# Half of the down projections of four feed-forward sublayers as seven block products

## The diff under test

Three blocks of each feed-forward sublayer (those that start at chunks 6, 10 and 14) get their down projection as seven block products for eight. The hidden features of a block are a 2x2 matrix of blocks A (half of the tokens by two chunks each), the weights one of blocks B (two chunks by half of the output). The products use sums S1 to S4 of A blocks, made by VectorE behind the up products (`mix_sum`), and sums T1 to T4 of B blocks (`mix_sums`), made by VectorE with the running value kept in PSUM banks 4 and 5, where ScalarE has put B12. Each product is added to `y` as soon as it stands (`mix_out`); products that share an output go on in the same bank. A block takes two groups of four weight loads where it took one: B12, B21, B11 and the place of T2, then T1, T3, B22 and T4. B12 of the first group is not split. The diff, cut:

```diff
+MIXED = (6, 10, 14)
...
+                if c0 in MIXED:
+                    MIX_NO[len(SLOT)] = len(MIX_NO)
+                    AUX.add(len(SLOT))
+                    turn = group([("mix", b, c0, w) for w in ("B12", "B21", "B11", "T2")])
+                    MIX_NO[len(SLOT)] = len(MIX_NO)
+                    turn = group([("mix", b, c0, w) for w in ("T1", "T3", "B22", "T4")])
+                    continue
...
-    TASKS += ([("sums", _u)] if _u in SUM_NO else []) + [("split", _u)]
+    TASKS += ([("sums", _u)] if _u in SUM_NO else [("mix_sums", _u)] if _u in MIX_NO else [])
+    TASKS += [("split", _u)] if _u not in AUX else []
+SPLITS = [sum(_i not in AUX for _i in range(_u + 1)) for _u in range(UNITS)]
...
+MIXES = (("A12", "B21", (0, 1, 2), True, 0, 0), ("A11", "B11", (0, 1, 2), True, 0, 0),
+         ("S2", "T2", (0, 1, 2), False, 0, 1), ("S1", "T1", (3, 6, 7), True, 3, 1),
+         ("S3", "T3", (0, 1, 2), False, 3, 1), ("S4", "B22", (3, 6, 7), False, 0, 1),
+         ("A22", "T4", (0, 1, 2), False, 3, 0))
+MIX_SUMS_BEHIND = {(0, 0): (1,), (0, 1): (2,), (0, 2): (3,), (1, 0): (4,), (2, 0): (5,)}
+MIX_BLOCKS = ("A21", "A12", "A11", "A22")
...
-                first = max([i for i in SUM_NO if i <= u], default=-9)
-
-                need = range(u, u + 4) if kind == "sums" else (() if u < first + 4 else (u,))
+                first = max([i for i in (*SUM_NO, *MIX_NO) if i <= u], default=-9)
+                need = range(u, u + 4) if kind in ("sums", "mix_sums") else (() if u < first + 4 else (u,))
                 if any(before(i) is not None and (before(i) not in self.free_at or self.clock < self.free_at[before(i)]
                                                   + (ahead if LOADED[i] else 0.0)) for i in need):
                     break
             self.add(0.0, kind, u)
+            if kind == "mix_sums" and u in AUX:
+                self.free(u, "mix", MIX_NO[u] + 1)
...
+    def mixes(b, n):
+        c0 = FFN_BLOCKS[n][0]
+        for i, (_, w, *_) in enumerate(MIXES):
+            u = UNIT["mix", b, c0, w]
+            for t in range(3):
+                d = len(s.d)
+                s.d[b, n, i, t] = d
+                s.weights(until=u)
+                s.add(1.37, "mix", b, n, i, t, d)
+                if t == 2:
+                    s.free(u, "out", d + 1)
+                for part in MIX_SUMS_BEHIND.get((i, t), ()):
+                    s.add(0, "mix_sum", b, c0 + 2, part)
+                s.weights()
...
+                    if mixed(c):
+                        for part in range(4) if c == c0 else (0,):
+                            s.add(0, "mix_sum", b, c, part)
+                if mixed(c0):
+                    mixes(b, n)
+                elif n < len(FFN_BLOCKS) - 1:
...
+        mix_bytes = 2 * 2 * HALF * 4
+        mix_at = {"A11": spot["hid"], "A12": spot["hid"] + mix_bytes, "A22": spot["hid"] + 2 * mix_bytes,
+                  "S1": spot["hid"] + 3 * mix_bytes, "S2": spot["g_pre"]}
+        mix = {n: over(f"mix_{n}", [P, 2, 2, HALF], at, F32R) for n, at in mix_at.items()}
+        raw_mix = {n: over(f"raw_mix_{n}", [P, 2, 2, HALF], at) for n, at in mix_at.items()}
+        mix["S3"], mix["S4"] = mix["A11"], mix["A12"]
+        raw_s3 = over("raw_s3", [P, 2, HALF], spot["rope"])
+        raw_s4 = [over("raw_s4", [P, HALF], spot["g_pre"] + mix_bytes), r_sum]
...
+        def mix_place():
+            return ps[:, 4:6, :].rearrange("p a n -> p (a n)")
...
+                    of = mix_group(u)
+                    if of in AUX and u == of + 2:
+                        pool.wait_ge(mix_w, 7 * (MIX_NO[of] // 2) + 1)
+                    elif of is not None and of not in AUX and u == of + 2:
+                        pool.wait_ge(mix_w, 7 * (MIX_NO[of] // 2) + 6)
...
+            def mix_product(b, n, i, t, d):
+                c0 = FFN_BLOCKS[n][0]
+                no, p = mix_no(b, c0), work.pairs[b, c0 + 2, 1] // 2
+                a, w, banks, first, _, _ = MIXES[i]
+                u = UNIT["mix", b, c0, w]
+                if t == 0:
+                    pe.wait_ge(w_split, SPLITS[u])
+                    if a[0] == "A":
+                        pe.wait_ge(pair_done, work.lows[p] + {"A12": 1, "A11": 2, "A22": 3}[a])
+                    else:
+                        pe.wait_ge(mix_lo, 7 * no + {"S2": 3, "S1": 4, "S4": 6, "S3": 7}[a])
+                before_ = {1: 0, 2: 1, 4: 2, 5: 3, 6: 4}.get(i)
+                if before_ is not None:
+                    pe.wait_ge(y_done, work.d[b, n, before_, t] + 1)
+                for e in range(2):
+                    mm = mm3(ps[:, banks[t], :], [mix[a][:, j, e, toks(t)] for j in range(2)], unit(u, e * WIDE, WIDE),
+                             first and e == 0, e == 1, chained=i > 0)
...
-                s, n, first = SLOT[u], unit_columns(u), sum_group(u)
-                if first is None or u == first:
+                s, n, first, of = SLOT[u], unit_columns(u), sum_group(u), mix_group(u)
+                if of in AUX and u == of + 3:
+                    act.wait_ge(mix_w, 7 * (MIX_NO[of] // 2) + 2)
+                elif of is not None and of not in AUX and u != of + 2:
+                    act.wait_ge(mix_w, 7 * (MIX_NO[of] // 2) + {0: 5, 1: 3, 3: 7}[u - of])
+                elif first is None or u == first:
...
+                        if not mixed(c):
+                            to = hid[:, 0, hid_chunk(c) + chunk, cols(half)]
+                        elif o > 0:
+                            to = mix[MIX_BLOCKS[o]][:, 0, hid_chunk(c) // 2, :]
+                            if o > 1:
+                                act.wait_ge(mix_raw, 10 * mix_no(b, c) + 5 * (hid_chunk(c) // 2) + o - 1)
+                        else:
+                            return
+                        act.activation(to, ps[:, PAIR_BANKS[1][i % 3], 0:HALF], ACT.Copy).then_inc(pair_hi, 1)
...
+            def mix_sums(u):
+                b12 = u if u in AUX else u + 1
+                act.wait_ge(w_loaded[SLOT[b12]], 16 * LOADS[b12])
+                b, c0 = next((at[1], at[2]) for at, i in UNIT.items() if i == u)
+                n = FFN_BLOCKS.index((c0, 4))
+                if u not in AUX:
+                    act.wait_ge(mix_w, 7 * (MIX_NO[u] // 2) + 2)
+                elif FFN_BLOCKS[n - 1][0] in MIXED:
+                    act.wait_ge(mix_w, 7 * (MIX_NO[u] // 2))
+                else:
+                    act.wait_ge(y_done, work.d[b, n - 1, TILES - 1, 1] + 1)
+                act.activation(mix_place(), w_stage[:, SLOT[b12], :], ACT.Copy).then_inc(mix_copied, 1)
+            def mix_sum(b, c, part):
+                no, e = mix_no(b, c), hid_chunk(c) // 2
+                if part == 0:
+                    act.wait_ge(mix_raw, 10 * no + 5 * e + 2)
+                    act.activation(mix["S2"][:, 0, e, :], gates[3], ACT.Copy).then_inc(mix_hi, 1)
+                    act.wait_ge(mix_raw, 10 * no + 5 * e + 3)
+                    act.activation(mix["S1"][:, 0, e, :], ps[:, 7, 0:HALF], ACT.Copy).then_inc(mix_hi, 1)
+                elif part > 3:
+                    n = FFN_BLOCKS.index((block_start(c), 4))
+                    act.wait_ge(out_full, work.d[b, n, part - 4, 2] + 1)
+                    act.wait_ge(mix_raw, 10 * no + 10)
+                    if part == 4:
+                        for e in range(2):
+                            act.activation(mix["S4"][:, 0, e, :], raw_s4[e][:, :], ACT.Copy).then_inc(mix_hi, 1)
+                    else:
+                        act.activation(mix["S3"][:, 0], raw_s3[:, :, :], ACT.Copy).then_inc(mix_hi, 1)
...
+            def mixed_low(b, c, o):
+                no, e = work.pairs[b, c, 1] // 2, hid_chunk(c) // 2
+                block = mix[MIX_BLOCKS[o]]
+                dve.wait_ge(pair_hi, work.lows[no] + o)
+                dve.tensor_tensor(block[:, 1, e, :], ps[:, PAIR_BANKS[1][(4, 5, 6)[o - 1] % 3], 0:HALF],
+                                  block[:, 0, e, :].bitcast(F32), ALU.subtract).then_inc(pair_done, 1)
...
+                    if g and mixed(c):
+                        if o in (1, 2):
+                            mixed_low(b, c, o)
+                    elif g:
                         _, _, chunk, half = PAIR_OUT[o]
                         at_ = hid_chunk(c) + chunk
-                        dve.wait_ge(pair_hi, 4 * no + o + 1)
+                        dve.wait_ge(pair_hi, work.lows[no] + o + 1)
                         dve.tensor_tensor(hid[:, 1, at_, cols(half)], out_of(o), hid[:, 0, at_, cols(half)].bitcast(F32),
                                           ALU.subtract).then_inc(pair_done, 1)
...
                 elif i == 5:
                     summed(out_of(2), u_sum)
                     times_gate(2)
+                    if g and mixed(c):
+                        e = hid_chunk(c) // 2
+                        dve.wait_ge(pair_prod, 4 * no + 3)
+                        dve.tensor_tensor(raw_s3[:, e, :], out_of(2), gates[0], ALU.subtract).then_inc(mix_raw, 1)
...
```

(145 more changed lines are left out.)

21 lines of the change are left out of this document (9 added, 12 removed).

## The computation

```python
D_MODEL, D_FF = 1024, 2816

def swiglu(x, w_gate, w_up, w_down):
    return (jax.nn.silu(x @ w_gate) * (x @ w_up)) @ w_down

def encoder_layer(x, ffn1, mix_pre_g, mixer_fn, mixer_params, mix_post_g, ffn2):
    pre1, wg1, wu1, wd1, post1 = ffn1
    x = x + FFN_RESIDUAL_WEIGHT * rms_norm(swiglu(rms_norm(x, pre1), wg1, wu1, wd1), post1)
    ...
```

## Baseline

| what | value |
| --- | --- |
| measured, three runs | 2707.0 us median (2706.85 to 2708.75) |
| span of the profiled execution | 2705.6 us |
| TensorE matmul busy | 2659.2 us, 98% |
| VectorE busy | 1400.8 us, 52% |
| ScalarE busy | 951.9 us, 35% |
| GpSimd busy | 1575.1 us, 58% |
| DMA | 211.01 MB, mean 78 GB/s |
| granted TensorE clock | 0.998 of full speed |

### Its profile

The page is one execution under the profiler, slowest core; times in us unless marked ns, Lnnn a source line. Parts: engine busy times, 40 slices in busy tenths (PEclk is TensorE's granted clock), DMA queues, the critical chain, the costliest instruction groups (busy, mean ns, idle before and its releaser), DMA issues.

```text
span 2705.6 us, 36753 instructions
## 1 busy us (share of the span) xinstructions
PE 2659.2 (98%) x14476; PEld 2477.3 (92%) x14476; DVE 1400.8 (52%) x2546; ACT 951.9 (35%) x1580; POOL 1575.1 (58%) x852
## 2 busy tenths in 40 slices
PE   8999999999999999999999999999999999999998
PEld 8899999899879899999899999998899798999998
DVE  5643333679866543333764333337766576433335
ACT  4232332444343232232432322244344342323323
POOL 2576866768443585686536865684211325767665
PEclk9999999999999999999999999999999999999999
DMA  3222221323313121222321221241001222222213
GB/s 134 78 71 65 77 83 58 109 96 99 120 55 115 59 77 55 70 78 78 133 86 63 78 78 55 71 140 68 11 23 32 71 85 72 71 71 77 80 55 125
DMA packets 61946, 211.01 MB, mean 78 GB/s; under 512 B 8016, under 2 KB 11600, under 8 KB 61776
## 3 DMA queue, kind: packets, MB, share of 16 engines
q1 hardware_dynamic: 54384, 185.95, 20.8%
q10 hardware_dynamic: 7392, 22.71, 2.2%
HBM read 193.62 MB, written 12.58 MB: 76 GB/s over the span
## 4 chain that ended last, share of the span: by engine, by line
PE 84%; DVE 11%; issue 2%; ACT 1%; POOL 1%; DMA 1%; ACTq 0%; SPq 0%; DVEq 0%; POOLq 0%
PE ps L1109 27%; PE ps L1111 27%; PE ps L1110 27%; DVE raw_sum L1822 2%; DVE sum L1822 1%; DVE y L1829 1%; DVE x L1840 1%; PE ps L1226 1%; PE ps L1383 1%; DVE y L1846 1%; DVE ps L1962 1%; PE ps L1240 1%; DVE pair L1720 1%; POOL pacc L1096 0%; DVE xn L1893 0%
## 5 line engine op out<-in xcount | busy, mean ns | idle before, releaser
L1056 POOL TENSOR_TENSOR w_lo<-w_stage,w_hi 128x1024 fp32r<-128x1024 f32 (+1 forms) x455 | 1018.6, 2267 | 589.7 <-ACT w_hi L1445 583.6
L1109 PE MATMUL ps<-xn,w_hi 128*128 128x384 f32 x1920 | 644.3, 336 | 2.5 <-issue 1.6
L1110 PE MATMUL ps<-xn,w_hi 128*128 128x384 f32 x1920 | 642.5, 335 | 0.0
L1111 PE MATMUL ps<-xn,w_lo 128*128 128x384 f32 x1920 | 642.1, 334 | 0.0
L1445 ACT ACTIVATE w_hi<-w_stage 128x1024 fp32r<-128x1024 f32 (+1 forms) x455 | 436.4, 983 | 98.1 <-POOL w_stage L1067 54.7
L1109 PE MATMUL ps<-w_hi,hid 128*128 128x512 f32 x1056 | 412.7, 391 | 4.9 <-DVE y L1834 3.4
L1111 PE MATMUL ps<-w_hi,hid 128*128 128x512 f32 x1056 | 411.5, 390 | 0.0
L1110 PE MATMUL ps<-w_lo,hid 128*128 128x512 f32 x1056 | 411.3, 390 | 0.0
L1829 DVE TENSOR_TENSOR y<-y,ps 128x512 f32<-128x512 f32 x276 | 188.4, 686 | 343.6 <-PE ps L1111 343.3
L1109 PEld LDWEIGHTS ps<-xn,w_hi 128*128 128x128 f32 x1920 | 360.8, 188 | 5.8 <-issue 5.1
L1110 PEld LDWEIGHTS ps<-xn,w_hi 128*128 128x128 f32 x1920 | 360.8, 188 | 0.8
(11 more groups left out here) (219 smaller groups left out, 3872.1 us busy)
## 6 DMA issues: line engine op xcount, KB each, us to landing
w_stage<-weights SPq DMA_DIRECT2D x311, 512.0 KB, 3.7
x_kept<-x ACTq DMA_DIRECT2D x18, 512.0 KB, 2.6
x<-x_kept ACTq DMA_DIRECT2D x18, 512.0 KB, 7.6
g_pre<-rows SPq DMA_DIRECT2D x7, 512.0 KB, 5.4
spread_w<-spread_in SPq DMA_DIRECT2D x6, 576.0 KB, 6.5
late_spread_w<-spread_in SPq DMA_DIRECT2D x6, 576.0 KB, 6.5
x<-x_in SPq DMA_DIRECT2D x6, 512.0 KB, 8.1
g_post<-rows SPq DMA_DIRECT2D x6, 512.0 KB, 5.5
```

The costliest lines, as they stand in the source:

```text
L1056: pool.tensor_tensor(w_lo[:, s, 0:n], w_stage[:, s, 0:n], w_hi[:, s, 0:n].bitcast(F32), ALU.subtract).then_inc(w_split, 1)
L1109: pe.matmul(out, a[0], m[0], start=start, stop=False)
L1110: pe.matmul(out, a[0], m[1], start=False, stop=False)
L1111: return pe.matmul(out, a[1], m[0], start=False, stop=stop)
```

## Forecast, written ahead of the run

TensorE, busy throughout at full clock, was taken to bound the changed blocks. Per block, waits of 3.7 and 2.7 us less 4.1 us saved gave 2.3 us more, 28 us in all: 2735 us, range 2685 to 2755.

## Measured

Run time went up by 3.2%.

The kernel with the change took 2793.4 us (median; 2790.7 to 2800.3) against 2706.9 us: a ratio of 1.032 with a 95% interval of 1.0305 to 1.0335, so 86 us slower. The span of the profiled execution went from 2705.6 to 2788.9 us, 83.3 us more.

What follows compares the result with a forecast made beforehand.

Steps and rivals of the forecast that it cites:

- The saving: Down projection of each changed block: 126 of 144 matmuls remain, 0.227 us each, saving 4.1 us per block, 49 us in twelve.
- The second wait: Ahead of the fourth product: T1 needs 7.8 us of sums, rounding and split against 4.1, so TensorE waits about 3.7 us.
- The first wait: Ahead of the first product: B21's rounding slips behind the hidden chunk's, so its split comes about 2.7 us late.
- 3.7 + 2.7 - 4.1 = 2.3 us more per block: Per changed block: two waits for weight splits less the matmul saving, 28 us more in all, giving 2735 us.
- The strongest way to the other side: Changed blocks: weight steps run earlier than counted, both splits come in time, 49 us saved, 2658 us; chance of faster 0.25.

## Afterwards

### Why the prediction was wrong in size and right in direction

The forecast was slower, 2735 us with a range up to 2755; measured were 2793.4 us. The main cause of the outcome: in each of the twelve changed blocks TensorE waits twice for weights that are prepared late, 72.5 us in all, and 19 of these 24 waits are followed by a stretch at half the clock, which with the sublayers' ends costs another 48 us; the ends also wait 11 us longer, and the seven products save only 49 us.

- The saving, 18 matmuls of 0.227 us per block or 49 us, was right: in the first changed block the down projection's 38.15 us are 28.6 us for 126 matmuls at that price, 6.0 us of waits and 3.4 us of lowered clock.
- The second wait was forecast at 3.7 us, from the sums' place behind the sixth tile: one addition to y, three 1,024-wide operations on VectorE, a rounding and a split against one product of 4.1 us. The trace has 3.77 us, by this very chain, with 1.21 to 1.23 us for each of the three. Without the sums of this weight group these waits were gone, with as many splits on GpSimd, and the kernel took 2741.5 us.
- The first wait was forecast at 2.7 us and is 2.24: the weight sums on VectorE delay the up products' sums, then the hidden chunk's rounding, then the weight's rounding behind it in ScalarE's order. With these sums two products earlier, and nothing left out, this wait was gone and the kernel took 2769.1 us.
- The step that failed is the sum, "3.7 + 2.7 - 4.1 = 2.3 us more per block". It priced a wait at its own length. The trace of the kernel before showed the clock at 1.00 in the windows that the forecast used, and this was carried into a kernel in which TensorE stands idle 24 more times. (The kernel before itself runs matmuls of no use at some places, `keep_busy`, which could have been a warning.) Behind the waits of the first changed block TensorE ran at 0.43 us per matmul for some microseconds; over the whole kernel the mean granted clock fell from 0.998 to 0.981, which is 47.6 us. About 37 us of this lie in the twelve changed blocks, by the granted clock of their down projections (0.87 to 0.96), so some 3 us per block that the sum put at nothing. With the waits filled by matmuls of no use the clock was 1.00 in the same places and 0.994 on the whole, so it is the idle time that lowers it; the time fell by 8.5 us only, since the fillings, with the waits left, took 96.0 us where the waits had taken 72.5, and the ends of the sublayers waited 9 us longer. The Trainium skill describes on the page "TensorE: Matmul & The Clock Gate", in "HAM oscillation — how this bites in real kernels", a kernel whose waits for DMA, of about 3 to 5 us between bursts of matmuls, let each next burst start at the lower clock. This trace agrees for all twelve waits of 3.8 us, and 2.24 us were enough in seven of twelve.
- A second term was missing: the ends of the sublayers, where TensorE's waits ahead of the transposes rose from 18.5 to 29.7 us. The new groups of weights turn the order of the ring slots, so that the next sublayer's first weight lies in the slot that is freed last, and its splits fall among the small operations of the norms: the seven on two float32 columns take 51.8 us in all, where they took 30.2. In a kernel that had none of the long waits in the blocks any more, handing out the slots in the order in which they come free brought 10.7 us (2698.5 to 2687.8 us), and these operations went from 53.9 to 34.6 us.
- Together: -49 + 72.5 + 47.6 + 11.2 = 82 us, where the spans differ by 83.
- The strongest way to the other side was named as both splits coming in time, with the whole 49 us left. That was too simple. With both in time (the second by leaving its sums out) the kernel still took 2738.2 us, since TensorE then waited 30.5 us for additions to y. Behind them stood two subtractions with both operands in SBUF, of 1.46 and 2.71 us beside GpSimd's splits instead of 0.55. Moved four tiles back, where they still took 1.93 and 1.64 us, they cost no such wait, and the kernel took 2698.5 us, 0.9955 of the time before. So the added work that this kernel keeps did not make it slow by its amount, but by its place, and each wait that went uncovered the next engine's. For the sums of the second weight group, which are left out there, this is not shown.

What stays open: whether all sums of the second weight group can be made in time. The runs below 2707 us leave these sums out, with five operations of 1.2 us per block on VectorE; no kernel that has them earlier was run. Nor is it settled why the sublayers' ends still wait 8 us more than before with the slots in order.

### What to carry to other kernels

When a kernel that keeps TensorE busy without a break gets fewer but later-fed products, price each new wait twice: its length, and the stretch at the lower clock behind it, here nothing or up to 1.7 us for a wait of 2.24, and 1.4 to 3 us for one of 3.8. When work is added to engines that have time to spare, follow the fixed order of each engine from the slot's release to the product; the averages here (VectorE 61% busy, GpSimd 60%) said nothing of it. After a wait is taken away, look for the one that it hid, and when slots are handed out in rotation, look at who gets the last-freed one.

### What the runs showed of the hardware that was not expected

A wait of 2.24 us was enough for the granted clock to fall to half in the first changed block (mean 0.59 in the 4 us behind it); behind the wait of the same kind in the second block it stayed at 1.00 and the matmuls kept 0.23 us. Of the twelve waits of 2.24 to 2.31 us seven lowered the clock, of the twelve of 3.8 us all did, so the same short idle time does not always cost the same.

VectorE operations with both operands in SBUF are held up by GpSimd's subtractions, however small they are. At the end of the first sublayer of the kernel with the change, VectorE and then GpSimd show (start us, length):

```profile
536.41 2.33 DVE L1892 TENSOR_TENSOR pair<-pair 128x2 f32<-128x2 f32 x1
538.77 2.30 DVE L1894 TENSOR_TENSOR pair<-pair 128x2 f32<-128x2 f32 x1
541.11 0.16 DVE L1896 SCALAR_TENSOR_TENSOR pair<-pair 128x2 f32<-128x2 f32 x1
```

```profile
536.30 4.75 POOL L1150 TENSOR_TENSOR w_lo<-w_stage,w_hi 128x1024 fp32r<-128x1024 f32 x2
```

Two operations on two columns take 2.33 and 2.30 us, the length of the two splits beside them; the next one, behind them, takes 0.16. Over the whole kernel the median of either operation is 0.16 us. Operations of 384 columns with one operand in PSUM kept their 0.55 to 0.57 us beside the splits (in the kernel before, from 376.48 to 381.25, with three splits from 377.11). The Trainium skill states this on the page "SBUF — State Buffer", in "Who interferes with whom": a VectorE instruction with two SBUF inputs contends with a GpSimd instruction that reads SBUF, and the later one waits. The traces agree, with these numbers.
